# Order of the experts in a fused MoE decoder trunk: the wide items at places 1, 3 and 5 in place of 2, 4 and 6

**Profile.** The page is one execution under the profiler, slowest core; times in us unless marked ns, Lnnn a source line. Parts: engine busy times, 40 slices in busy tenths (PEclk is TensorE's granted clock), DMA queues, the critical chain, the costliest instruction groups (busy, mean ns, idle before and its releaser), DMA issues.

```text
span 1238.5 us, 20372 instructions
## 1 busy us (share of the span) xinstructions
PE 1201.4 (97%) x8373; PEld 616.4 (50%) x8374; DVE 313.4 (25%) x710; ACT 252.4 (20%) x485; POOL 40.6 (3%) x60
## 2 busy tenths in 40 slices
PE   7999999999999999899999999999999999999996
PEld 4865777778765534334333433443343343334333
DVE  3364676667272311010001002001100100100011
ACT  2252433333263111011021011102101101110111
POOL 2100000000201120000000000000000000000001
PEclk9999999999999999999999999999999999999999
DMA  9613654336635799999999999999999999999994
GB/s 342 231 69 123 217 204 144 129 126 237 241 119 201 318 381 423 419 422 426 419 419 427 418 419 424 422 418 420 427 417 419 426 421 418 423 424 400 421 426 166
DMA packets 73309, 413.19 MB, mean 334 GB/s; under 512 B 6622, under 2 KB 11996, under 8 KB 64780
## 3 DMA queue, kind: packets, MB, share of 16 engines
q1 hardware_dynamic: 71744, 410.41, 81.9%
q0 software_dynamic: 944, 1.29, 0.4%
q10 hardware_dynamic: 540, 0.29, 0.1%
HBM read 410.91 MB, written 1.05 MB: 333 GB/s over the span
## 4 chain that ended last, share of the span: by engine, by line
PE 84%; DMA 7%; DVE 3%; issue 2%; ACT 2%; POOL 0%; ACTq 0%; DVEq 0%; POOLq 0%; SPq 0%
PE ps L1548 19%; PE ps L1528 11%; PE ps L1523 6%; PE ps L1506 6%; PE ps L1620 5%; DMA ring<-in_moe_w_up 4%; PE ps L1221 4%; PE ps L1217 4%; PE ps L1218 4%; PE ps L1510 3%; PE ps L1583 3%; PE ps L1393 2%; PE ps L1603 2%; PE ps L1183 2%; DMA ring<-in_moe_w_down 2%
## 5 line engine op out<-in xcount | busy, mean ns | idle before, releaser
L1548 PE MATMUL ps<-ring,arena 128*64 128x448 f32 x640 | 250.4, 545 | 7.0 <-issue 4.3
L1549 PE MATMUL ps<-ring,arena 128*64 128x448 f32 x640 | 250.5, 545 | 0.0
L1528 PE MATMUL ps<-ring,arena 128*32 128x448 f32 x1152 | 162.1, 539 | 0.0
L1548 PEld LDWEIGHTS ps<-ring,arena 128*64 128x64 f32 x640 | 84.7, 137 | 153.1 <-issue 139.2
L1529 PE MATMUL ps<-ring,arena 128*32 128x448 f32 x384 | 160.0, 539 | 0.0
L1620 PE MATMUL ps<-ring,arena 128*64 128x512 f32 x280 | 124.4, 595 | 0.3 <-DMA ring<-in_moe_w_down 0.3
L1621 PE MATMUL ps<-ring,arena 128*64 128x512 f32 x280 | 124.4, 595 | 0.0
L2098 DVE TENSOR_TENSOR arena<-arena,ps 64x448 f32<-64x448 f32 (+1 forms) x64 | 38.5, 613 | 303.0 <-ACT arena L974 153.6
L1523 PE MATMUL ps<-ring,arena 128*32 128x448 f32 x768 | 91.2, 542 | 5.4 <-DVE arena L2098 4.0
L1528 PEld LDWEIGHTS ps<-ring,arena 128*32 128x32 f32 x1152 | 50.9, 110 | 90.9 <-issue 90.9
L1844 DVE TENSOR_TENSOR w_lo<-ring,w_hi 128x2048 fp32r<-128x2048 f32 x33 | 75.5, 2291 | 60.0 <-ACT w_hi L860 58.6
(11 more groups left out here) (301 smaller groups left out, 1428.7 us busy)
## 6 DMA issues: line engine op xcount, KB each, us to landing
ring<-in_moe_w_down SPq DMA_DIRECT2D x64, 1792.0 KB, 24.2
ring<-in_moe_w_gate SPq DMA_DIRECT2D x125, 896.0 KB, 18.2
ring<-in_moe_w_up SPq DMA_DIRECT2D x125, 896.0 KB, 19.3
ring<-in_ffn_w_gate SPq DMA_DIRECT2D x5, 2048.0 KB, 7.8
ring<-in_ffn_w_up SPq DMA_DIRECT2D x5, 2048.0 KB, 8.2
ring<-in_ffn_w_down SPq DMA_DIRECT2D x5, 2048.0 KB, 7.9
ring<-in_mla_w_o SPq DMA_DIRECT2D x2, 2048.0 KB, 25.6
ring<-in_swa_w_q SPq DMA_DIRECT2D x2, 2048.0 KB, 8.5
```

The source lines that it names most:

```text
L1528: pe.matmul(ps[32 * j:32 * j + 32, c, 0:CH], thirds[j], wu[:, c * CH:(c + 1) * CH], start=first, stop=last)
L1548: pe.matmul(ps[0:NARROW, c, 0:CH], lhs, wu[:, cols], start=(k == 0), stop=(k == KD - 1))
L1549: mm = pe.matmul(ps[64:64 + NARROW, c, 0:CH], lhs, wg[:, cols], start=(k == 0), stop=(k == KD - 1))
```

**Old kernel.**

- Median of 3 runs: 1241.17 us (1240.88 to 1242.95)
- Profiled execution: 1240.27 us, span 1238.5 us
- TensorE busy: 1201.4 us, 97% of the span
- VectorE, ScalarE, GpSimd busy: 25%, 20%, 3%
- Moved by DMA: 413.19 MB, mean 334 GB/s
- Chain that ended last: PE 84%, DMA 7%, DVE 3%

**Computes.**

```python
def moe(xn, w_router, w_gate, w_up, w_down):          # D=1024, 8 experts, F=3584
    logits = xn @ w_router
    top_val, top_idx = lax.top_k(logits, 2)
    top_w = softmax(top_val)
    gates = sum(one_hot(top_idx, 8) * top_w[..., None], axis=-2)
    hg = einsum('sd,edf->sef', xs, w_gate)
    hu = einsum('sd,edf->sef', xs, w_up)
    hh = silu(hg) * hu * gs[..., None]
    return einsum('sef,efd->sd', hh, w_down)          # summed over the experts
```

**Patch.** One constant is another: at places 0 to 7 the ranks 0, 7, 2, 6, 3, 5, 4, 1 are taken. Narrow (N) and wide (W) items came as N N W N W N W N and come as N W N W N W N N. No other line differs.

```diff
-RANK_AT = (0, 2, 7, 3, 6, 4, 5, 1)
+RANK_AT = (0, 7, 2, 6, 3, 5, 4, 1)
```

**Effect.** The kernel now needs 1.1% more time.

| | before | after |
|---|---|---|
| Median, both on the same chip | 1241.03 us | 1254.98 us |
| Ratio of after to before, 95% interval | | 1.0111 (1.0099 to 1.0124) |
| Span of the profiled execution | 1238.5 us | 1252.0 us |
| TensorE busy | 1201.4 us | 1203.4 us |
| Moved by DMA | 413.19 MB | 413.19 MB |

The account below looks back on a forecast made before the run. Weight transfers and TensorE run nearly level, with the last weights setting the end. Held-back transfers of 8 to 12 us, + 2 for later wide items, - 1 of sag, give 9 to 13 us more: 1252 us, range 1246 to 1259.

Parts of the forecast that it names:

- The balance of the two streams: Expert phase: transfers take 104.6 us per expert, a narrow item 87.9 us on TensorE, a wide one 122.4 us.
- TensorE's wait of 3.3 us: Between two narrow items before the change; taken off 91.2 us to give 87.9 us for a narrow item.
- the transfers set the end: Before each wide item the lead is nearly gone, about 5 us, and the last weights set the kernel's end.
- the second item overflows the ring: Second item, now wide: lead reaches 36.2 us, so SyncE holds transfers back about 8 us, up to 12.
- the wait ahead of the second item: The 3.3 us wait; if it stays where it is, held-back transfers rise from about 8 to up to 12 us.
- the 18.4 us of lead: Transfers' lead at the end of item 0: about 5 + 16.7 - 3.3 us.
- the 28 that the ring was said to hold: Most lead the ring holds, in us: 16 pieces are 34.9 us, pieces being read and arriving take some 5 to 8.
- The small terms: The two later wide items overflow by about 1 us each; the 1 us of sag before the change goes.
- the lost time can't be won back: At the end two narrow items drain 33 us from a lead of at most 28, and TensorE waits for weights.
- The other side named: Ring takes the surplus, the 3.3 us wait goes, nothing starves: 1237 us; chance of faster 0.04.

Follow-up runs that it names:

- the four other kernels: Order N W N N W N W N, 1254.64 us; N W W N N W N N, 1281.14 us; two extra 1.835 MB transfers in the order after, 1253.69 us, and before, 1250.46 us.

**Why the prediction was right.**

The cause: the kernel moves the same 44.04 MB for every expert, at 421 to 422 GB/s, and ends when the last weights have come and been used. By the end of the first item the transfers are some 18 us ahead of the products (their lead, an estimate worked back from the wide items before the change, ahead of which nearly none was left). With a wide item second, the ring is full while that item is still computing, and 14.9 us of transfer time are missing between 550 and 650 us (359 GB/s instead of 422). Nothing wins it back: the last weights land 13.5 us later. The kernel takes 1254.98 us instead of 1241.03.

- **The balance of the two streams held.** It was said that a narrow item takes less time on TensorE than its weights take to arrive and a wide one more. From the gathers of the kernel after (117.2 us from a narrow item's to a wide one's, 92.5 back) and the distance from a gather to the end of its item (15.7 us in a narrow, 21.8 in a wide one), a narrow item is 86.4 us and a wide one 123.3, against 104.6 for the transfers. The forecast had 87.9 and 122.4. Its narrow item was the one behind TensorE's wait of 3.3 us, and the granted clock was 0.66 of full from 505 to 510 us, behind TensorE's idle time.
- **That the transfers set the end held.** Two extra transfers in the second item, 8.7 us, made the order before 9.4 us slower (95% interval of the ratio 1.0054 to 1.0087), and cost the new order nothing (1253.69 us). But the streams are more level than the forecast's words: before the change TensorE waited for weights for 1.7 us in all after 500 us, so this shows what more bytes cost, and not what fewer would save.
- **That the second item overflows the ring held; the overflow was put too small.** Forecast were 8 us of held-back transfers, 12 if the wait ahead of the second item stays; it stayed, and measured were 14.9. The step that missed is the length of the wide second item, put at 122.4 us, or 3.3 more with the wait. It took 128.4 us, from 503.3 us to its end at 609.92 + 21.8: 3.8 us of wait, 123.3 of the item itself, and some 1.3 behind the wait, where the granted clock was 0.66 from 505 to 510 us. The kernel's time came out 3 us above the 1252 us of the forecast. With the 18.4 us of lead that the forecast had at the end of the first item, the lead comes to 18.4 + (128.4 - 104.6) = 42.2 us, and less the 14.9 lost to 27.3, close to the 28 that the ring was said to hold.
- **The small terms held.** The two later wide items lose 1.2 and 0.5 us (forecast: 1 each), and 1.4 us of low rate that the kernel before had between 1100 and 1150 us went (forecast: 1).
- **That the lost time can't be won back held, but it doesn't hang on the two narrow items at the end,** which the forecast named as the place where it comes due. The second of them is where TensorE waits for weights in the kernel after (11.1 us, all behind 1137 us). With only the first wide item moved and a single narrow one last, the kernel took 1254.64 us, and TensorE waited 9.4 us for weights between 719 and 800 us, in the second of the two narrow items behind the first wide one. Once transfer time is lost, it is paid wherever the ring next runs empty.
- **The other side named** was that the ring takes the surplus and the wait of 3.3 us between two narrow items goes, for 1237 us. Neither came: the wait was 3.8 us, now ahead of a wide item, and the ring overflowed. With two wide items in a row from the second place on, 41.9 us of transfer time went missing and the kernel took 1281.14 us: the ring takes nothing more once it is full.

The Trainium skill, in "Perfetto Trace Analysis" under Roofline, says that one active core may pull more than its HBM share but is bounded by its 16 DMA engines at about 435 GB/s. The trace agrees: from 550 to 650 us the kernel before moved 422 GB/s with the DMA share at 1.01, all 16 engines busy and the rate a little under that bound.

**What to carry to other kernels.**

Where transfers and computation are nearly level, the transfers must not stand idle for a full buffer, as what they lose is paid at the end. Keep a ledger of the lead, item by item: spend a full buffer on items that compute faster than they load, put items that compute longer where the buffer is nearly empty, and alternate from there. A test by doses tells which stream it is: extra bytes that cost nothing went into idle transfer time, and extra bytes that cost their full time say that there was none.

**What the runs showed of the hardware that was not expected.**

Between the first and the second item TensorE waits for something that the profile doesn't name, in every order: 3.3 us before, 3.8 us after, 3.2 to 3.8 us in the four other kernels, whether a narrow or a wide item comes second. No such wait shows at the later starts of the kernel before and after, two narrow items in a row at 1137 us included. But from the first wide item to a second wide one directly behind it, it was 6.04 us, with the granted clock at 0.77 and 0.55 in the two windows of 5 us from 632 us on. In 632:639 of that kernel an instruction queue of the DMA engines moved three packets (count, MB, share of the engines' time):

```profile
q8 instruction: 3, 0.05, 2.9%
```

In the 8 us around the wait of 3.8 us (500:508 of the kernel after) it moved one. The Trainium skill, in "Runtime: NRT & Kernel Launch" under Instruction fetch mechanics, says that a taken branch whose target isn't in the two pages at hand forces a fetch before execution goes on. The loop's jump back and the choice of the narrow or the wide path may be such branches. The three packets fit that for the long wait and the one doesn't decide it for the short ones; no run takes a branch away, so the cause of these waits stays open. A wait of TensorE at a full ring is lost transfer time as well: behind the wait of 6.04 us the rate was 117 and 49 GB/s (637:642 and 642:647).
